# One hybrid decoder layer on eight cores: the next stage's key products between the row transposes and the output products, the meta scores in the ring of three banks, the key transposes among the head projections, and the second layer norm two steps later

## The chip, the cores and the metric

The kernel runs on the 8 cores of one Trainium2 chip, four cores on each of two dies. Every core runs the same program on its own part of the data. The metric is the device time of the slowest core in microseconds (us). A core has a matrix engine (PE in the profile, TensorE; its weight loads are PEld), a vector engine (DVE), an activation engine (ACT), a general engine (POOL), and a queue engine that only issues DMAs here (SP). Engines run their own instruction streams in order and meet through semaphores. PE writes into eight PSUM banks of 128x512 floats; ACT and DVE empty them.

## What is computed

The reference is one inference step of a decoder layer, for a prompt of 16384 tokens and for 128 sample sequences of 8 tokens. Cut to what matters here:

```python
qa, ka, va, hq, hf, hi, hg, ga, gb = split_columns(x @ w_in_l)
o_attn, attn_state = attn_fn(qa, ka, va)             # window 128, meta tokens always visible, learned sinks
q, k, v, log_f = hgrn_gates(hq, hf, hi, lb)
o_hg, hg_state = hgrn_fn(q, k, v, log_f)             # gated linear recurrence, 8 heads of 128x128 state
o_hg = rms_norm(o_hg, norm_g_l) * silu(hg)
merged = sigmoid(ga) * o_attn + sigmoid(gb) * o_hg
x = layer_norm(ALPHA * x + merged @ w_out_l, ln1_g_l, ln1_b_l)
ffn_out, conv_state = conv_ffn(x, conv_buf, w_up_l, conv_w_l, conv_b_l, w_down_l)
x = layer_norm(ALPHA * x + ffn_out, ln2_g_l, ln2_b_l)
```

## The kernel before, in words

Each core takes 2048 prompt tokens in four stages of 512 (stages 1 to 4), and ahead of them a stage 0 with 128 halo tokens and 128 sample tokens. A stage's tokens are worked in four rows of 128 (j = 0 to 3). All weights are in 35 units of 128x4096 (1 MB in bf16), and three buffers (`sb_wbuf`) hold three units at a time; a unit's load is issued two units ahead, once the unit that held the buffer is used up.

One product of a unit is a **pass**: eight matmuls with 128x512 outputs that accumulate in one PSUM bank. `chunk` (line 535) makes passes with the weights as the stationary side, `token_rows` (line 542) those with a row of tokens as the stationary side. `fill` takes the next bank of a ring and waits until the instruction that empties that bank's last occupant has run. The rings are RING_D (banks 0 to 2, all passes of the mixers and the merge), RING_C (banks 3 and 4: attention scores and, before, the meta scores), RING_M (banks 5 to 7: attention outputs, recurrence products, transposes), RING_K (bank 3: key transposes of the recurrence).

The order of the work is one list of steps, written out by `step_order()`. Every engine walks the same list and does its own part of each step, so the list fixes the order on all five engines. After stage 0, each stage st from 1 to 4 has four parts:

- **mixers**: 32 dense passes (`hi`, then the gates `ga`, `hg`, `gb`), and woven between them the attention of the 16 pairs (row j, key head k) and the recurrence. `sc` is a score step: four short matmuls, two exponentials on ACT (line 995), a mask product on DVE (line 1208); `av` is its product with the values (lines 578 to 582), normalised on DVE (1217, 1219). `meta` makes the scores of one row against the 16 meta tokens (line 564, exponentials on line 986). `hga`, `hgo`, `hgu` are scores, outputs and state update of the recurrence; DVE adds the state update (line 1241) and ACT copies the state (line 1018) for the next `hgo`. `ket` transposes one head's keys (line 772, emptied by ACT on line 910). `ln2` of row j of the stage before is done on DVE (lines 1118 to 1128) with its reciprocal root on POOL (1411, 1413), and SP then stores the row (1605).
- **merge**: `mrg` combines both branches of a row on DVE (lines 1290, 1292, 1296), `mtr` transposes it on PE (820) into a bank that ACT empties (1043), `wo` is the output product in two halves (line 542), added to the residual on DVE (1302) from `xtok`, which SP loads in two halves (1526). `ln1` is the first layer norm, `xb` its bf16 copy on ACT (1058), `xtr` the transpose (833) and ACT's copy of it (1063). Woven between are the next stage's key passes `kd`, key/value passes `kv` and query passes `q` (units U_KD, U_KV, U_Q, U_Q + 1).
- **up**: 44 passes of the ConvFFN (352 matmuls), with the convolution on DVE.
- **down**: the head projections `hf`, `hq` of the next stage, and the down products `dn` (line 858), with `lna` and `lnb` of the next stage's recurrence on ACT, DVE and POOL.

Of the kernel before, what the change touches and what calls it, by code (L numbers as in the profile page):

```python
# [61 lines left out]
def step_order():  # L62
# [6 lines left out]
    def put(st, *steps):  # L69
        o.extend((st, s) for s in steps)  # L70

    def rows(st):
        return [0, 1, 2, 3] if st else [3, 4]
# [16 lines left out]
    def queries(half):  # L90
        return [("unit", U_Q + half)], [("q", 4 * half + i) for i in range(4)]
# [24 lines left out]
    def mixers(st):  # L116
# [22 lines left out]
        for n in range(max(len(dense), len(back))):  # L139
            if st > 1 and n % 4 == 0 and n < 16:  # L140
                put(st - 1, ("ln2", n // 4))
            if n < len(dense):
                put(st, *dense[n])
            if n < len(back):
                put(st, *back[n])

    def merge(st, nxt):

        r = rows(st)
        ku, kd, vu, kv = keys(nxt) if nxt else ([], [], [], [])  # L150
        put(st, ("unit", U_O), ("mrg", r[0]), ("mtr", r[0]))
        for n, j in enumerate(r):
            if n + 1 < len(r):
                put(st, ("mrg", r[n + 1]))
            put(st, ("wo", j, 0))
            if nxt:
                put(nxt, *(ku if n == 0 else []), kd[n])
            if n + 1 < len(r):
                put(st, ("mtr", r[n + 1]))
        put(st, ("unit", U_O + 1))  # L160
        for n, j in enumerate(r):
            put(st, ("wo", j, 1), ("ln1", j))
            if nxt:
                put(nxt, *(vu if n == 0 else []), kv[n])
            if n:
                put(st, ("xb", r[n - 1]), ("xtr", r[n - 1]))
        for half in range(2):
            if nxt:
                u, q = queries(half)
                put(nxt, *u, *q)  # L170
            if half == 0:
                put(st, ("xb", r[-1]))
        put(st, ("xtr", r[-1]))
# [23 lines left out]
    def down(st, nxt):  # L197
# [12 lines left out]
        a, b = ln_steps(0), ln_steps(4)  # L210
# [7 lines left out]
        for h in range(4):  # L218
            put(nxt, ("ket", h))
        f_unit(nxt, 2)  # L220
        f_unit(nxt, 3)
# [77 lines left out]
def _build(values, bank_of, final):  # L299
# [46 lines left out]
    with contextlib.ExitStack() as es:  # L346
# [161 lines left out]
        def pe_program():  # L508
# [48 lines left out]
            def meta_scores(st, j):  # L557
                t = T(st)
                jq = row(st, j) * 128
                for h2 in range(2):  # L560
                    hs = slice(h2 * 64, (h2 + 1) * 64)
                    b = fill(RING_C, ("meta", st, j, h2), G["eM"], st, j, h2)
# [159 lines left out]
            for st, s in ORDER:  # L722
# [3 lines left out]
                if kind == "unit":  # L726
                    u = s[1]
# [39 lines left out]
                elif kind == "ket":  # L767
                    h = s[1]
                    b = fill(RING_K if st else RING_M, ("ke", st, h), G["ke"], st, h)
# [965 lines left out]
```

## Time and profile before

| | |
|---|---|
| three runs | 1735.04, 1735.63, 1900.65 us; median 1735.63 |
| the profiled execution | 1737.56 us, span of its slowest core (core 3) 1736.5 us |
| spans of the eight cores | 1716.7 to 1736.5 us |
| granted TensorE clock, mean of a core | 0.892 to 0.900 |
| busy: PE, DVE, ACT, POOL | 1362.1, 964.4, 747.9, 197.8 us |

The times in the trace count from the span's start on core 3. Stages 1 to 4 fill it from about 410 us on: the mixers of stage 3, for instance, run from 1105 to 1211.3, its merge to 1286.7, its up part to 1362.6, its down part to 1434. PE is the engine to read: an idle time in square brackets stands before the instruction that it delayed, with what ended it. The granted clock is 1.00 at TensorE's higher level (2.4 GHz) and 0.5 at its lower one (1.2 GHz); a stretch's value is the mean of the two over time.

### The profile page before, as it was taken

Reading aid. Unit: us, or ns where it says so; the run is one execution under the profiler, and the core shown is the slowest. Engines: PE = TensorE matmul, PEld = TensorE weight load, DVE = VectorE, ACT = ScalarE, POOL = GpSimd, SP = SyncE. Lnnn points to the kernel's source line nnn. Section 1 sums busy time; section 2 is a strip of 40 time slices with the busy share of each in tenths; the row PEclk is TensorE's granted clock in tenths of the full one; section 3 lists DMA queues with packets and bytes.
Section 4 is the critical chain, followed back from the end, with each engine's and each line's share of the span. In section 5 each row is a group of like instructions: output and inputs, shape, how many; then the busy total and the mean of one; then the engine's idle time right before and its main releaser. Section 6 shows DMA issues by size and latency. Waiting matters only on the chain.

```text
span 1736.5 us, 27414 instructions; the slowest of 8 cores (1716.7 to 1736.5 us)
## 1 busy us (share of the span) xinstructions
PE 1362.1 (78%) x8636; PEld 665.8 (38%) x8636; DVE 964.4 (56%) x1941; ACT 747.9 (43%) x1334; POOL 197.8 (11%) x255
## 2 busy tenths in 40 slices
PE   4465753677886899997877999888789997875994
PEld 2242432233443455443433444344334443432442
DVE  1441267354465387565654665666637666665744
ACT  2353233245652465335623544465255444623530
POOL 1120110021030000221210001212000022210001
PEclk9688665698998999998989999999899999986997
DMA  9899988969953333865223443463234432331441
GB/s 165 189 219 207 195 205 263 202 145 170 170 161 115 102 122 127 207 181 146 103 89 137 146 149 142 127 209 145 73 131 164 150 135 85 123 128 55 152 164 73
DMA packets 65437, 259.21 MB, mean 149 GB/s; under 512 B 8226, under 2 KB 29858, under 8 KB 41586
## 3 DMA queue, kind: packets, MB, share of 16 engines
q1 hardware_dynamic: 52482, 211.36, 35.5%
q0 software_dynamic: 12816, 46.11, 18.2%
q8 instruction: 74, 1.21, 0.3%
q14 instruction: 65, 0.53, 0.1%
HBM read 258.57 MB, written 60.45 MB: 184 GB/s over the span
## 4 chain that ended last, share of the span: by engine, by line
PE 59%; DMA 12%; DVE 11%; issue 8%; ACT 7%; POOL 1%; DVEq 0%; ACTq 0%; SPq 0%; POOLq 0%
PE pb L535 29%; PE pb L542 17%; PE pb L858 6%; DMA sb_wbuf<-W 5%; DMA Wb<-sb_wbuf 3%; DMA sb_wbuf<-Wb 3%; DVE sb_stat L1118 2%; DVE sp_gt L1170 1%; PE pb L552 1%; DVE sb_S L1241 1%; DMA ss_kTc<-s 1%; ACT sb_tg L966 1%; ACT sp_kb L1043 1%; POOL sb_rs L1411 1%; ACT sb_xb L1058 1%
## 5 line engine op out<-in xcount | busy, mean ns | idle before, releaser
L535 PE MATMUL pb<-sp_ke,sb_wbuf 128*128 128x512 bf16 x1408 | 313.1, 380 | 4.5 <-ACT sp_ke L1063 4.5
L535 PEld LDWEIGHTS pb<-sp_ke,sb_wbuf 128*128 128x128 bf16 x1408 | 136.1, 98 | 161.2 <-issue 7.2
L542 PE MATMUL pb<-sb_wbuf,sb_xTb 128*128 128x512 bf16 x576 | 143.8, 399 | 8.2 <-ACT sb_v_st L946 4.6
L542 PE MATMUL pb<-sb_wbuf,sp_xTb 128*128 128x512 bf16 x576 | 142.6, 396 | 4.6 <-DMA sb_wbuf<-Wb 4.6
L535 PE MATMUL pb<-sb_xTb,sb_wbuf 128*128 128x512 bf16 x448 | 113.2, 417 | 14.7 <-DMA sb_xTb<-xT 5.5
L966 ACT ACTIVATE sb_tg<-pb 128x512 f32<-128x512 f32 x108 | 64.1, 594 | 117.6 <-PE pb L542 117.3
L1208 DVE TENSOR_TENSOR sb_xe<-sb_xe,sb_masks 128x512 bf16<-128x512 bf16 x136 | 61.2, 468 | 85.2 <-ACT sb_xe L995 82.8
L1080 ACT ACTIVATE sp_rg<-pb 128x512 f32<-128x512 f32 x88 | 52.6, 598 | 127.6 <-PE pb L535 127.6
L535 PE MATMUL pb<-sp_xTb,sb_wbuf 128*128 128x512 bf16 x448 | 106.1, 398 | 0.0
L858 PE MATMUL pb<-sb_wbuf,sb_xe 128*128 128x512 bf16 x448 | 98.3, 379 | 0.0
L542 PE MATMUL pb<-sb_wbuf,sp_kb 128*128 128x512 bf16 x256 | 76.6, 454 | 22.8 <-ACT sp_kb L1043 22.8
L535 PE MATMUL pb<-ss_xTw,sb_wbuf 128*128 128x256 bf16 (+1 forms) x288 | 46.4, 329 | 50.3 <-DMA sb_wbuf<-W 35.7
L1335 DVE SCALAR_TENSOR_TENSOR sp_rg<-sp_rg,sb_cw 128x512 f32<-128x512 f32 (+1 forms) x110 | 73.9, 671 | 19.5 <-ACT sp_rg L1083 17.5
L542 PEld LDWEIGHTS pb<-sb_wbuf,sb_xTb 128*128 128x128 bf16 x576 | 55.0, 102 | 73.5 <-issue 20.4
L542 PEld LDWEIGHTS pb<-sb_wbuf,sp_xTb 128*128 128x128 bf16 x576 | 54.7, 101 | 68.6 <-issue 14.3
L1452 POOL CAST sp_bufA<-sp_gt 128x512 bf16<-128x512 f32 x32 | 27.2, 851 | 465.3 <-DVE sp_gt L1160 465.3
L1337 DVE SCALAR_TENSOR_TENSOR sp_rg<-sp_rg,sb_cw 128x512 f32<-128x512 f32 (+1 forms) x110 | 73.8, 671 | 11.5
L995 ACT ACTIVATE sb_xe<-pb 128x512 bf16<-128x512 f32 x136 | 73.3, 593 | 10.9 <-PE pb L552 10.9
L535 PEld LDWEIGHTS pb<-sb_xTb,sb_wbuf 128*128 128x128 bf16 x448 | 47.0, 106 | 78.4 <-issue 35.4
L542 PE MATMUL pb<-sb_wbuf,ss_xTw 128*128 128x512 bf16 x200 | 56.5, 440 | 18.1 <-DMA sb_wbuf<-W 18.1
L1083 ACT ACTIVATE sp_rg<-pb,sb_cb,sb_cw 128x512 f32<-128x512 f32 x88 | 68.0, 773 | 0.0
L535 PEld LDWEIGHTS pb<-sp_xTb,sb_wbuf 128*128 128x128 bf16 x448 | 45.6, 102 | 57.7 <-issue 10.2
(261 smaller groups left out, 2230.7 us busy)
## 6 DMA issues: line engine op xcount, KB each, us to landing
sb_wbuf<-Wb SPq DMA_DIRECT2D x134, 1024.0 KB, 5.2
sb_wbuf<-W POOLq DMA_DIRECT2D x24, 1024.0 KB, 15.5
Wb<-sb_wbuf SPq DMA_DIRECT2D x24, 1024.0 KB, 11.8
Wb<-W POOLq DMA_DIRECT2D x11, 1024.0 KB, 13.6
sb_xe<-xtok SPq DMA_DIRECT2D x34, 256.0 KB, 5.5
y<-sp_x SPq DMA_DIRECT2D x16, 512.0 KB, 2.9
ss_s0f<-s SPq DMA_DIRECT2D x8, 512.0 KB, 5.7
ss_kTc<-s SPq DMA_DIRECT2D x8, 512.0 KB, 5.7
```

The costliest lines, as they stand in the source:

```text
L535: ins = pe.matmul(pb[b][:, 0:n], lhsT=w[:, k, c4 * 128:(c4 + 1) * 128], rhs=rhs(k), start=(k == 0), stop=(k == 7))
L542: ins = pe.matmul(pb[b][0:m, :], lhsT=lhs(k), rhs=w[:, k, :], start=(k == 0), stop=(k == 7))
L858: ins = pe.matmul(pb[b][:, :], lhsT=t["hT"][m][:, jr:jr + 128], rhs=w[U_DN + 3 * chh + kg][:, kq, :], start=(m == 0), stop=(m == NFF - 1))
L966: act.activation(out=tg[n % 2][:], in_=pb[bank(kind, st, half, j)][:, :], func=AF.Tanh, scale=0.5).then_inc(*G["tg"].up(st, kind, half, j))
L995: act.activation(out=eT[n % 3][:, h2, :], in_=pb[bank("sc", st, j, k, h2)][:, :], func=AF.Exp).then_inc(*G["eT"].up(st, j, k, h2))
L1080: act.activation(out=t["uc"][m % 2][:, 2:514], in_=pb[b][:, :], func=AF.Copy).then_inc(*G["uc"].up(st, m))
L1083: act.activation(out=t["ct"][m % 2][:], in_=pb[b][:, :], func=AF.Identity, scale=cw[:, m, 2:3], bias=cb[:, m:m + 1]).then_inc(*G["ct"].up( ...
L1118: dve.bn_stats(out=stat6[n][:, hh, :], in_=src[:, hh * 512:(hh + 1) * 512]).then_inc(*G["ln_bn"].up(which, st, j, hh))
L1208: ins = dve.tensor_tensor(out=e, in0=e, in1=masks[:, mi:mi + 2, :].unsqueeze(2).broadcast_to([128, 2, 2, 128]), op=ALU.mult)
L1335: dve.scalar_tensor_tensor(out=co, in0=u1, scalar=cw[:, m, 1:2], in1=co, op0=ALU.mult, op1=ALU.add).then_inc(*G["conv1"].up(st, m))
L1337: dve.scalar_tensor_tensor(out=co, in0=u0, scalar=cw[:, m, 0:1], in1=co, op0=ALU.mult, op1=ALU.add).then_inc(*G["conv"].up(st, m))
L1452: pool.tensor_copy(out=t["qq"][:, h, :, :].rearrange("p m (a t) -> p m a t", t=64)[:, :, 0:3:2, :], in_=qv).then_inc(*G["q_d"].up(st, h))
```

## The change

It is made in `step_order()` and in the choice of ring at two places. In the mixers of stages 2 to 4, `ln2` of the stage before stands two steps later (steps 2, 6, 10, 14 of 32 rather than 0, 4, 8, 12). The first two `mrg` of a stage stand after steps 29 and 31 of its mixers. In the merge, the next stage's `kd` pass of a row stands between that row's `mtr` and its `wo`; `xb` and `xtr` stand one to two rows later, and the last two `xtr` among the query passes. The key unit's step comes before the first `wo`. In the down part, the four `ket` that stood in a block each stand between an `hf` and an `hq`. The meta scores and the last four `ket` of a stage take their banks from RING_M. Nothing is computed otherwise.

```diff
@@ mixers(st) @@
-            if st > 1 and n % 4 == 0 and n < 16:
+            if st > 1 and n % 4 == 2 and n < 16:
                 put(st - 1, ("ln2", n // 4))
             if n < len(dense):
                 put(st, *dense[n])
             if n < len(back):
                 put(st, *back[n])
+            if st and n in (29, 31):
+                put(st, ("mrg", (n - 29) // 2))
@@ merge(st, nxt) @@
-        r = rows(st)
-        ku, kd, vu, kv = keys(nxt) if nxt else ([], [], [], [])
-        put(st, ("unit", U_O), ("mrg", r[0]), ("mtr", r[0]))
-        for n, j in enumerate(r):
-            if n + 1 < len(r):
-                put(st, ("mrg", r[n + 1]))
-            put(st, ("wo", j, 0))
-            if nxt:
-                put(nxt, *(ku if n == 0 else []), kd[n])
-            if n + 1 < len(r):
-                put(st, ("mtr", r[n + 1]))
-        put(st, ("unit", U_O + 1))
-        for n, j in enumerate(r):
-            put(st, ("wo", j, 1), ("ln1", j))
-            if nxt:
-                put(nxt, *(vu if n == 0 else []), kv[n])
-            if n:
-                put(st, ("xb", r[n - 1]), ("xtr", r[n - 1]))
-        for half in range(2):
-            if nxt:
-                u, q = queries(half)
-                put(nxt, *u, *q)
-            if half == 0:
-                put(st, ("xb", r[-1]))
-        put(st, ("xtr", r[-1]))
+        if not nxt:
+            put(st, ("unit", U_O), ("mtr", 0))
+            for j in range(4):
+                if j < 2:
+                    put(st, ("mrg", j + 2))
+                put(st, ("wo", j, 0), *([("mtr", j + 1)] if j < 3 else []))
+            put(st, ("unit", U_O + 1))
+            for j in range(4):
+                put(st, ("wo", j, 1), *([("xb", j - 1)] if j else []), ("ln1", j), *([("xtr", j - 1)] if j else []))
+            put(st, ("xb", 3), ("xtr", 3))
+            return
+        ku, kd, vu, kv = keys(nxt)
+        put(st, ("unit", U_O), ("mtr", 0))
+        put(nxt, *ku)
+        for j in range(4):
+            put(nxt, kd[j])
+            if j < 2:
+                put(st, ("mrg", j + 2))
+            put(st, ("wo", j, 0), *([("mtr", j + 1)] if j < 3 else []))
+        put(st, ("unit", U_O + 1), ("wo", 0, 1), ("ln1", 0))
+        put(nxt, *vu, kv[0])
+        put(st, ("wo", 1, 1), ("xb", 0), ("ln1", 1))
+        put(nxt, kv[1])
+        put(st, ("wo", 2, 1), ("xtr", 0), ("xb", 1), ("ln1", 2))
+        put(nxt, kv[2])
+        put(st, ("wo", 3, 1), ("xb", 2), ("ln1", 3))
+        (u0, q0), (u1, q1) = queries(0), queries(1)
+        put(nxt, kv[3], *u0, q0[0])
+        put(st, ("xtr", 1))
+        put(nxt, *q0[1:])
+        put(st, ("xtr", 2), ("xb", 3))
+        put(nxt, *u1, *q1[0:3])
+        put(st, ("xtr", 3))
+        put(nxt, q1[3])
@@ down(st, nxt) @@
-        for h in range(4):
-            put(nxt, ("ket", h))
-        f_unit(nxt, 2)
-        f_unit(nxt, 3)
+        for i in (2, 3):
+            put(nxt, ("unit", U_F + i))
+            for h in (2 * i, 2 * i + 1):
+                put(nxt, ("hf", h), ("ket", h - 4), ("hq", h))
@@ meta_scores @@
-                    b = fill(RING_C, ("meta", st, j, h2), G["eM"], st, j, h2)
+                    b = fill(RING_M, ("meta", st, j, h2), G["eM"], st, j, h2)
@@ pe_program, kind == "ket" @@
-                    b = fill(RING_K if st else RING_M, ("ke", st, h), G["ke"], st, h)
+                    b = fill(RING_K if st and h < 4 else RING_M, ("ke", st, h), G["ke"], st, h)
```

Three places show what it does to the order on an engine. The first is PE at the start of the merge of stage 3: `sb_mb` is the merged row that is transposed, `sp_kb` its transpose as the output product reads it, `sp_xTb` the next stage's tokens. Before:

```order
L542 MATMUL pb<-sb_wbuf,sb_xTb 128x512 x56
L820 MATMUL pb<-sb_ident,sb_mb 128x128 x8
L542 MATMUL pb<-sb_wbuf,sp_kb 128x512 x8
L535 MATMUL pb<-sp_xTb,sb_wbuf 128x512 x8
L820 MATMUL pb<-sb_ident,sb_mb 128x128 x8
```

And in the changed kernel, whose lines are numbered 11 higher here:

```order
L553 MATMUL pb<-sb_wbuf,sb_xTb 128x512 x56
L831 MATMUL pb<-sb_ident,sb_mb 128x128 x8
L546 MATMUL pb<-sp_xTb,sb_wbuf 128x512 x8
L553 MATMUL pb<-sb_wbuf,sp_kb 128x512 x8
L831 MATMUL pb<-sb_ident,sb_mb 128x128 x8
```

The key pass has moved from behind the output product to between it and the transpose that the output product reads.

The second is SP's queue in the same merge, from the last weight loads of the mixers on; `sb_xe<-xtok` are the residual's halves. Before:

```order
L1526 DMA sb_xe<-xtok 128x512 x4
L1514 DMA sb_wbuf<-Wb 128x4096
L1526 DMA sb_xe<-xtok 128x512
L1514 DMA sb_wbuf<-Wb 128x4096
L1526 DMA sb_xe<-xtok 128x512 x3
```

And in the changed kernel, where the fourth row is the four second halves:

```order
L1525 DMA sb_wbuf<-Wb 128x4096 x4
L1537 DMA sb_xe<-xtok 128x512 x4
L1525 DMA sb_wbuf<-Wb 128x4096 x2
L1537 DMA sb_xe<-xtok 128x512 x4
L1525 DMA sb_wbuf<-Wb 128x4096 x2
```

The load of the key/value unit has moved ahead of the second half of row 0, so all four second halves now stand behind it.

The third is DVE in the middle of the mixers of stage 4: rows that read `sb_stat` and `sb_mv` are `ln2`, `sb_ATs` is the mask product of the recurrence's scores, `sb_S` the state update. Before:

```order
L1118 BN_STATS sb_stat<-sp_x 128x6 x2
L1120 BN_AGGR sb_mv<-sb_stat 128x2
L1122 SCALAR_TENSOR_TENSOR sp_x<-sp_x,sb_mv,sb_lnp 128x1024
L1128 SCALAR_TENSOR_TENSOR sp_x<-sp_x,sb_rs,sb_lnp 128x1024
L1227 TENSOR_TENSOR sb_ATs<-pb,sb_masks 128x512 x2
L1208 TENSOR_TENSOR sb_xe<-sb_xe,sb_masks 128x512 x2
L1217 RECIPROCAL sb_rden<-pb 128x4
L1219 TENSOR_TENSOR sp_rg<-pb,sb_rden 128x256
L1241 SCALAR_TENSOR_TENSOR sb_S<-sb_S,sb_dec,pb 128x128 x8
```

And in the changed kernel:

```order
L1238 TENSOR_TENSOR sb_ATs<-pb,sb_masks 128x512 x2
L1219 TENSOR_TENSOR sb_xe<-sb_xe,sb_masks 128x512 x2
L1228 RECIPROCAL sb_rden<-pb 128x4
L1230 TENSOR_TENSOR sp_rg<-pb,sb_rden 128x256
L1129 BN_STATS sb_stat<-sp_x 128x6 x2
L1131 BN_AGGR sb_mv<-sb_stat 128x2
L1133 SCALAR_TENSOR_TENSOR sp_x<-sp_x,sb_mv,sb_lnp 128x1024
L1139 SCALAR_TENSOR_TENSOR sp_x<-sp_x,sb_rs,sb_lnp 128x1024
L1252 SCALAR_TENSOR_TENSOR sb_S<-sb_S,sb_dec,pb 128x128 x8
```

The layer norm stood ahead of the mask product, and now stands directly ahead of the state update.

## Rows read from the trace of the kernel before

**Rows 1.** The page's first line.

```profile
span 1736.5 us, 27414 instructions; the slowest of 8 cores (1716.7 to 1736.5 us)
```

**Rows 2.** PE's waits: total us, times, longest.

```profile
PE pb L833 <- ACT sb_xb L1058: 49.0, 15, 8.3
...
PE pb L552 <- ACT sb_eM L986: 31.6, 17, 5.7
PE pb L820 <- DVE sb_mb L1296: 26.9, 7, 5.9
...
PE pb L542 <- ACT sp_kb L1043: 22.8, 16, 1.5
PE pb L578 <- DVE sb_xe L1208: 16.3, 10, 5.0
...
PE pb L772 <- ACT sp_ke L910: 10.7, 11, 1.2
PE pb L772 <- ACT sb_xe L995: 7.3, 11, 0.9
...
PE pb L637 <- ACT sp_x L1009: 6.1, 12, 1.1
...
PE pb L621 <- DVE sb_ATs L1227: 6.1, 3, 2.1
```

**Rows 3.** Stretches of core 3: length, busy by engine, granted clock, DMA share, GB/s.

```profile
518.00:597.00 79.00, 54.91 (x261) 24.94 (x262) 36.77 (x41) 24.67 (x40) 0.00 (x0) 0.87 0.34 115
...
956.50:1032.40 75.90, 75.90 (x352) 34.43 (x353) 52.59 (x109) 40.16 (x67) 0.00 (x0) 1.00 0.45 151
...
1105.00:1211.30 106.30, 88.97 (x722) 43.62 (x719) 66.45 (x149) 59.86 (x108) 23.98 (x28) 0.94 0.53 160
1211.30:1286.70 75.40, 51.47 (x258) 23.60 (x258) 36.69 (x41) 25.17 (x41) 0.00 (x0) 0.91 0.30 104
...
1536.60:1598.00 61.40, 28.81 (x131) 13.38 (x131) 36.51 (x41) 15.99 (x22) 0.00 (x0) 0.69 0.19 69
```

**Rows 4.** PE in the merge of stage 3: start, length, instruction, idle before.

```profile
1216.86 1.01 PE L820 MATMUL pb<-sb_ident,sb_mb 128*128 128x128 bf16 x8 [5.49 <-DVE sb_mb L1296]
1219.24 3.57 PE L542 MATMUL pb<-sb_wbuf,sp_kb 128*128 128x512 bf16 x8 [1.37 <-ACT sp_kb L1043]
...
1227.59 1.89 PE L542 MATMUL pb<-sb_wbuf,sp_kb 128*128 128x512 bf16 x8 [1.47 <-ACT sp_kb L1043]
...
1245.72 1.89 PE L542 MATMUL pb<-sb_wbuf,sp_xTb 128*128 128x512 bf16 x8 [1.73 <-DMA sb_wbuf<-Wb]
```

**Rows 5.** DVE in the merge of stage 3.

```profile
1208.83 0.69 DVE L1190 SCALAR_TENSOR_TENSOR sp_gt<-sb_tg,sp_gt 128x512 bf16<-128x512 f32 x1 [0.87 <-ACT sb_tg L966]
...
1212.89 1.22 DVE L1290 TENSOR_TENSOR sp_rg<-sp_rg,sp_gt 128x1024 f32<-128x1024 bf16 x1
...
1216.82 1.23 DVE L1290 TENSOR_TENSOR sp_rg<-sp_rg,sp_gt 128x1024 f32<-128x1024 bf16 x1
...
1244.09 0.69 DVE L1302 SCALAR_TENSOR_TENSOR sp_x<-sb_xe,pb 128x512 f32<-128x512 f32 x1 [2.76 <-PE pb L542]
...
1249.76 0.68 DVE L1302 SCALAR_TENSOR_TENSOR sp_x<-sb_xe,pb 128x512 f32<-128x512 f32 x1
...
1253.70 1.28 DVE L1128 SCALAR_TENSOR_TENSOR sp_x<-sp_x,sb_rs,sb_lnp 128x1024 f32<-128x1024 f32 x1 [0.17 <-DVE sp_x L1122]
```

**Rows 6.** SP's queue in that merge: the key/value unit's load.

```profile
1240.61 0.33 SPq L1514 DMA_DIRECT2D sb_wbuf<-Wb  x1
```

**Rows 7.** Line 1526, the residual's halves: issue to landing.

```profile
DMA to landing us min/median/max: 2.3/5.5/16.6
```

**Rows 8.** PE in the down part of stage 2, behind the four `ket`.

```profile
1069.79 16.46 PE L535 MATMUL pb<-sb_xTb,sb_wbuf 128*128 128x512 bf16 x64
```

**Rows 9.** DVE at the start of the mixers of stage 3: first and last of an `ln2`.

```profile
1110.31 1.28 DVE L1118 BATCH_NORM_STATS2 sb_stat<-sp_x 128x6 f32<-128x512 f32 x2
...
1114.20 1.28 DVE L1128 SCALAR_TENSOR_TENSOR sp_x<-sp_x,sb_rs,sb_lnp 128x1024 f32<-128x1024 f32 x1 [0.90 <-POOL sb_rs L1413]
```

## The prediction

> **What bounds the kernel now.** I read four views in this order. The page's first line gives the frame: a span of 1736.5 us on the slowest of eight cores that lie within 20 us of each other [rows 1]. The sum is made against the profiled execution's own 1737.56 us, which is 1.9 us above the median of 1735.63. Second, PE by stretches [rows 3]: in the up part it is busy for all of 75.9 us at clock 1.00, so a pass of eight matmuls costs 75.9 / 352 x 8 = 1.73 us. In a merge it is busy for 51.5 of 75.4 us, in the mixers for 89.0 of 106.3, in the last merge for 28.8 of 61.4, and in all three the clock is under 1. So PE bounds the up and down parts, and in mixers and merges PE is held up by short chains through ACT and DVE. Third, PE's waits by releaser [rows 2], which name those chains: PE waits for the bf16 copy ahead of a transpose (49.0 us), for the meta scores' exponentials (31.6), for the merged row (26.9), for the transposed row (22.8), for the masked scores (16.3). Fourth, PE and DVE in one merge [rows 4, 5]: there the reader sees that the pass behind a long wait runs at half speed, 3.57 us for eight matmuls of which the next of its kind takes 1.89 (1.73 until the next can start).
>
> **The three merges with a next stage.** I walk stage 3, from the end of its dense passes at 1211.3 to 1286.7 [rows 3].
>
> First half, up to the first key/value pass: 1245.7 - 1211.3 = 34.4 us now [rows 4]. One `mrg` takes DVE 1216.82 - 1212.89 = 3.93 us [rows 5]. The first may now start when the gate of step 29 is done, 1208.83 + 0.6 = 1209.4, and is done at 1213.4; so the first transpose starts 2.1 us after the dense passes rather than 5.5 [rows 4]. Then PE has a key pass (1.73) to cover ACT's 1.4 to 1.5 us copy, so the four waits of that kind go. What is late next is DVE: four `mrg` (15.7), two gates (1.2) and one residual addition (0.6) behind 1209.4 end at 1226.9; the last transpose, the addition that frees its key pass's bank (0.6), and two passes put the end of `wo(3,0)` at 1231.2. Only then may the key/value unit be loaded, into the output unit's buffer. That took 1245.7 - 1240.6 = 5.1 us [rows 4, 6], so the first `kv` starts at 1236.3, 25.0 us behind the dense passes. Here the change also costs: only one pass stands in front of that load now, not two, so PE's wait of 1.73 grows to 3.4. Gain of this half: 34.4 - 25.0 = 9.4 us.
>
> Second half, 1286.7 - 1245.7 = 41.0 us now. PE has 15 passes (26.0) and four transposes of 0.44 (1.8): 27.8 us. The second half of row 0's residual is issued behind the 1 MB load, and the first layer norm needs it. The lower bound is no delay at all (PE's pass ends at 1233), the upper one the longest landing, 16.6 us [rows 7] behind 1231.5, which is 1248. I take 1237.3, one us behind the weight load that it follows on the same queue. Then DVE works through four rows: 5.7 us for the first (1249.76 - 1244.09) and 5.2 for each other (1249.76 to 1254.98) [rows 5], ending at 1258.7. PE's passes fit between, with waits that I find at the first transpose (1.2), two banks that DVE frees late (0.7, 0.4), two that ACT frees late because it stands at the next row's statistics or copy (0.8, 0.9), and the last transpose's copy (1.6), for which PE waits ahead of the last query pass: 5.6 us. 27.8 + 5.6 = 33.4, a gain of 7.6.
>
> Together 17.0 without slow passes. A stretch with waits of 2.1 and 3.4 us will not keep clock 1.00; I charge three passes at the lower level, 3 x (3.57 - 1.73) = 5.5, and write 5. So this merge gains 12, that of stage 2 the same, and that of stage 1, which takes 79.0 [rows 3], 15.7. **Three merges: -40 us** (bounds: 0 and 10 us of slow passes each, the late residual adding up to 10 each: -25 to -55).
>
> **The last merge**, 61.4 us with 28.8 busy [rows 3]. Nothing is woven in, so it is the DVE chain. The four `mrg`, gates and addition end 15.6 us behind the dense passes as above; the last transpose with its copy (2.3) and the passes `wo(3,0)` and `wo(0,1)` (3.5) make 21.4. Then come four rows of residual and layer norm, 5.7 + 3 x 5.2 = 21.3, since `xb` of a row now stands ahead of the next row's `ln1` on ACT, where it waited for that row's statistics (the longest wait of 8.3 us [rows 2]), and PE's next output product no longer comes late for DVE. The last copy, transpose and copy take about 3, one slow pass 1.8: 47.5. That is 14 less; I take 13 for joints that I don't see. **-13 us** (-8 to -16).
>
> **The key transposes in the down part.** Each of three blocks of four `ket` has three waits for ACT's copy of the one bank; 9 of the 11 waits of 10.7 us [rows 2] are these, 8.7 us, and each transpose's last 0.16 us no longer stands alone (+1.7). The 64 matmuls behind the block of stage 2 take 16.46 us where 8 passes are 13.8 [rows 8]: slow ones behind the waits, 2.6 us there and about half of that in the other two. Between an `hf` and an `hq` the copy is hidden by a pass of 1.73 us. **-14 us** (-10 to -16).
>
> **The mixers.** Meta scores in RING_M free RING_C for the scores: the 31.6 us of waits for `eM` go, and with the last four `ket` in RING_M the 7.3 us that these waited [rows 2]. With `ln2` two steps later the first masks are no longer behind it, and the mask product of the recurrence comes ahead of it: of 16.3 and 6.1 us, and of the 6.1 for ACT's copies behind them [rows 2], I count all as gone, 67 us in all. But `ln2` holds DVE for 1114.20 + 1.28 - 1110.31 = 5.2 us [rows 9] wherever it stands. At step 2 the masks come 1.2 and 1.3 us late, at step 6 by 3.2. At steps 10 and 14 it stands ahead of the state update: ACT waits in order for that update, so the next gate's and score's activations are 4 us late, and banks of RING_M that meta scores, recurrence and outputs now share come free later. Walking steps 10 to 18 I find 10.1 us of such waits. That is 15.8 in each of stages 2 to 4, 47, and 5 in stage 1, which has no `ln2`: 52. **-15 us** (from +12, if each stage loses 9 more in those rings, to -35).
>
> `mrg` at steps 29 and 31 delays two gates on DVE by 3.9 us each; ACT has their buffers free and PE's banks are freed by ACT, so nothing waits for it but the chain above. Storing `ln2` two steps later no longer holds back a weight load on SP's queue, and nothing waited for it. Stage 0 keeps its order but for a ring: nothing.
>
> **Sum:** -40 - 13 - 14 - 15 = -82: 1737.6 - 82 = 1655.6 for such an execution, and 1654 for the median.
>
> **A rule against it.** In the up part all the work is dense and the granted clock is 1.00 for 75.9 us at 216 ns a matmul [rows 3]; the other seven cores run the same program at the time. So denser merges should run at the higher level too.
> The Trainium skill (TensorE: Matmul & The Clock Gate, Seeing it yourself) says that once three cores of a die run dense matmuls the whole die is held to 13/16 of its clock. By that rule the 72 passes that grow denser would take 16/13 of 1.73 us, an estimate of 29 us more, and the time would be 1683. The trace disagrees: its densest stretch shows 1.00.
>
> **The rivals.**
> - *The rings and DVE take the mixers' gain back* (0.20). PE's waits only change their name: RING_M carries six kinds of occupant, and DVE has 66 of 106 us busy there and now stands ahead of the state update. For it: ACT and DVE are in order, and `ln2` does not shrink. Against: 67 us of waits go by name. Then the mixers give 0 and the merges 4 us less each: 1654 + 15 + 12 = 1681.
> - *The clock comes back as well* (0.14). If no wait is long enough to lower it, the 15 us charged to merges go, and the mixers' 0.94 [rows 3] rises a little: 1630. For it: 1.89 us follows the 1.47 and 1.73 us waits [rows 4]. Against: 3.4 us stay.
> - *Slower: the clock stays low through the merges* (0.03). Many waits near 1 us, spread evenly, in place of few long ones. A pass at the lower level costs 1.84 us more; all 72 of three merges would be +132, giving 1786. From 44 more slow passes than I charge it is slower than before. The last merge, at 0.69 with sparse work [rows 3], speaks for it; the merge of stage 3 at 0.91 with a third of its time idle speaks against.
> - *It does nothing* (0.03): the same chains through the same buffers set the pace whatever stands between: 1736. Against it: the 22.8 us for the transposed row have a pass beside them now.
>
> **The numbers.** My forecast (0.60) is 1654, its own range 1638 to 1670. The range for 8 in 10 takes in most of the first two rivals: 1628 to 1688. Two per cent, 35 us, is about what a measurement of this kernel can tell from no change. Faster by more needs under 1701: forecast and first two rivals, 0.93 with what of them lies beyond taken off; within 2 per cent 0.05; slower 0.02.
>
> **What would show it.** Right: the wait of transposed rows gone from PE's list; a merge of stage 3 of 60 to 65 us; the first merged row awaited 2 us; the key/value load awaited 3 to 4; the last merge under 50; no waits between `ket`; the `eM` waits gone while waits for the state update and for mask products in the mixers appear; mixers of 101 to 103. Wrong: merges over 70 (then DVE or the late residual), mixers over 106, or a clock under 0.87 in the merges.

## The result, and the profile after

The changed kernel takes 1661.86 us (median of four executions, 1655.27 to 1668.1) where 1654 was forecast. The ratio to the kernel before is 0.9576, with a 95% interval of 0.9513 to 0.9639: 74 us, or 4.2%, faster. Now and then an execution of any of these kernels ran with one die at a lower clock; all ratios leave such executions out, so some medians of the kernel before and of experiments lie above what their ratios say.

The page of the changed kernel, span and busy time:

```profile
span 1661.0 us, 27414 instructions; the slowest of 8 cores (1638.8 to 1661.0 us)
...
PE 1340.7 (81%) x8636; PEld 658.0 (40%) x8636; DVE 962.6 (58%) x1941; ACT 743.7 (45%) x1334; POOL 204.8 (12%) x255
```

PE's waits in it (total us, times, longest), to be laid beside [rows 2]; line numbers are 11 higher:

```profile
PE pb L589 <- DVE sb_xe L1219: 23.1, 13, 3.1
...
PE pb L844 <- ACT sb_xb L1069: 17.9, 7, 5.5
...
PE pb L831 <- DVE sb_mb L1307: 13.2, 7, 3.3
PE pb L553 <- DMA sb_wbuf<-Wb: 12.5, 3, 5.7
PE pb L563 <- ACT sb_xe L1006: 7.9, 6, 4.3
PE pb L648 <- ACT sp_x L1020: 7.9, 16, 2.0
PE pb L610 <- DVE sb_S L1252: 7.7, 11, 1.5
PE pb L575 <- DVE sp_x L1362: 6.8, 6, 3.0
...
PE pb L575 <- DVE sp_rg L1230: 6.0, 3, 2.3
...
PE pb L553 <- ACT sp_kb L1054: 5.5, 4, 1.4
```

The chains of a merge have shrunk: the wait for the bf16 copy fell from 49.0 to 17.9 us, for the merged row from 26.9 to 13.2, for the transposed row from 22.8 to 5.5. The 31.6 us for `eM` are gone. But the wait for the masked scores (DVE's `sb_xe`) rose from 16.3 to 23.1, and waits for the state update (`sb_S`), for attention outputs (`sp_rg`) and for down additions (DVE's `sp_x`) are new. These four stand in the mixers.

Stretches, as in [rows 3]: the mixers of stage 3, its merge, its up part; then the last merge:

```profile
1058.20:1165.50 107.30, 89.54 (x720) 43.38 (x718) 67.52 (x150) 59.19 (x108) 25.34 (x28) 0.94 0.58 159
1165.50:1223.80 58.30, 47.99 (x257) 22.55 (x258) 34.99 (x41) 24.59 (x40) 0.00 (x0) 0.97 0.36 132
1223.80:1313.60 89.80, 89.80 (x418) 40.70 (x417) 58.01 (x117) 45.55 (x75) 0.00 (x0) 1.00 0.42 153
...
1472.60:1520.50 47.90, 24.96 (x128) 12.08 (x129) 35.05 (x41) 15.96 (x22) 0.00 (x0) 0.74 0.26 90
```

The merge fell from 75.4 to 58.3 us and the last one from 61.4 to 47.9, while the mixers took 107.3 instead of 106.3. The third row holds the up part and the eight head projections behind it. The table adds up the whole span of each profile's slowest core, cut at the same instructions in both traces (us):

| | before | after | difference | forecast |
|---|---|---|---|---|
| up to stage 1's first meta score | 416.0 | 420.4 | +4.4 | 0 |
| mixers of stage 1, from there | 101.8 | 98.3 | -3.5 | -11.5 |
| mixers of stages 2, 3, 4 | 107.3, 106.1, 102.6 | 105.7, 107.3, 106.1 | +3.1 | -3.5 |
| three merges with a next stage | 79.5, 75.8, 75.3 | 61.1, 58.6, 58.3 | -52.6 | -40 |
| last merge | 60.6 | 47.9 | -12.7 | -13 |
| three down parts | 65.3, 59.0, 57.7 | 60.6, 52.9, 52.9 | -15.6 | -14 |
| the rest | | | +1.4 | 0 |
| span | 1736.5 | 1661.0 | -75.5 | -82 |

The sum came close by luck: two terms missed in opposite directions. The merges gave 13 us more than forecast, the mixers 15 less.

### The profile page after: what moved, and what is told of

It reads as the page before. It is cut to its first block, busy times and chain, and to the rows that moved or that the text cites. A ratio compares the mean times of both kernels' runs of the same rounds, so it can differ in the third digit from the quotient of the medians.

```text
span 1661.0 us, 27414 instructions; the slowest of 8 cores (1638.8 to 1661.0 us)
## 1 busy us (share of the span) xinstructions
PE 1340.7 (81%) x8636; PEld 658.0 (40%) x8636; DVE 962.6 (58%) x1941; ACT 743.7 (45%) x1334; POOL 204.8 (12%) x255
## 4 chain that ended last, share of the span: by engine, by line
PE 53%; DMA 17%; DVE 13%; issue 8%; ACT 5%; POOL 2%; DVEq 1%; ACTq 0%; SPq 0%; POOLq 0%
PE pb L546 30%; PE pb L553 11%; PE pb L869 7%; DMA Wb<-W 6%; DMA sb_wbuf<-W 4%; DVE sb_stat L1129 2%; DMA sb_wbuf<-Wb 2%; DVE sb_S L1252 2%; DMA metakv<-sb_kv 1%; POOL sb_rs L1422 1%; DMA sb_xTb<-cwv 1%; ACT sb_tg L977 1%; ACT sb_xe L1006 1%; DMA ss_s0f<-s 1%; DMA hs<-ss_s0f 1%
## 5 line engine op out<-in xcount | busy, mean ns | idle before, releaser
L546 PE MATMUL pb<-sb_xTb,sb_wbuf 128*128 128x512 bf16 x448 | 108.2, 400 | 21.1 <-DMA sb_wbuf<-Wb 6.5
L1219 DVE TENSOR_TENSOR sb_xe<-sb_xe,sb_masks 128x512 bf16<-128x512 bf16 x136 | 62.2, 477 | 85.4 <-ACT sb_xe L1006 83.1
L1091 ACT ACTIVATE sp_rg<-pb 128x512 f32<-128x512 f32 x88 | 52.6, 598 | 128.0 <-PE pb L546 128.0
L869 PE MATMUL pb<-sb_wbuf,sb_xe 128*128 128x512 bf16 x448 | 98.3, 379 | 0.0
L1348 DVE SCALAR_TENSOR_TENSOR sp_rg<-sp_rg,sb_cw 128x512 f32<-128x512 f32 (+1 forms) x110 | 73.8, 671 | 11.5
L553 PE MATMUL pb<-sb_wbuf,sp_kb 128*128 128x512 bf16 x256 | 64.7, 402 | 5.7 <-ACT sp_kb L1054 5.5
## 6 DMA issues: line engine op xcount, KB each, us to landing
sb_wbuf<-W POOLq DMA_DIRECT2D x24, 1024.0 KB, 15.8
Wb<-sb_wbuf SPq DMA_DIRECT2D x24, 1024.0 KB, 12.8
```

The source lines that it names most:

```text
L546: ins = pe.matmul(pb[b][:, 0:n], lhsT=w[:, k, c4 * 128:(c4 + 1) * 128], rhs=rhs(k), start=(k == 0), stop=(k == 7))
L553: ins = pe.matmul(pb[b][0:m, :], lhsT=lhs(k), rhs=w[:, k, :], start=(k == 0), stop=(k == 7))
L869: ins = pe.matmul(pb[b][:, :], lhsT=t["hT"][m][:, jr:jr + 128], rhs=w[U_DN + 3 * chh + kg][:, kq, :], start=(m == 0), stop=(m == NFF - 1))
L1091: act.activation(out=t["uc"][m % 2][:, 2:514], in_=pb[b][:, :], func=AF.Copy).then_inc(*G["uc"].up(st, m))
L1219: ins = dve.tensor_tensor(out=e, in0=e, in1=masks[:, mi:mi + 2, :].unsqueeze(2).broadcast_to([128, 2, 2, 128]), op=ALU.mult)
L1348: dve.scalar_tensor_tensor(out=co, in0=u0, scalar=cw[:, m, 0:1], in1=co, op0=ALU.mult, op1=ALU.add).then_inc(*G["conv"].up(st, m))
```

## Where the time went: two readings of the traces

PE in the merge of stage 3 (start, length, instruction, idle before):

```profile
1167.54 0.78 PE L831 MATMUL pb<-sb_ident,sb_mb 128*128 128x128 bf16 x8 [2.04 <-DVE sb_mb L1307]
1168.11 3.44 PE L546 MATMUL pb<-sp_xTb,sb_wbuf 128*128 128x512 bf16 x8
1171.38 1.89 PE L553 MATMUL pb<-sb_wbuf,sp_kb 128*128 128x512 bf16 x8
...
1190.24 1.89 PE L553 MATMUL pb<-sb_wbuf,sp_xTb 128*128 128x512 bf16 x8 [3.54 <-DMA sb_wbuf<-Wb]
```

The dense passes end at 1165.5. The first merged row is awaited 2.04 us (forecast 2.1), the first key/value pass starts 24.7 us later (25.0), and the load is awaited 3.54 (3.4). One pass runs at the lower clock level (3.44 us), and the pass behind the 3.54 us wait does not (1.89 us).

DVE in the mixers of stage 3: an `ln2` and the mask product behind it.

```profile
1085.76 1.28 DVE L1129 BATCH_NORM_STATS2 sb_stat<-sp_x 128x6 f32<-128x512 f32 x2
...
1089.64 1.28 DVE L1139 SCALAR_TENSOR_TENSOR sp_x<-sp_x,sb_rs,sb_lnp 128x1024 f32<-128x1024 f32 x1 [0.90 <-POOL sb_rs L1424]
1090.84 0.75 DVE L1219 TENSOR_TENSOR sb_xe<-sb_xe,sb_masks 128x512 bf16<-128x512 bf16 x2
```

And PE in the same mixers, at their start and behind that mask:

```profile
1062.86 0.40 PE L575 MATMUL pb<-sp_bufA,sb_kT_meta 64*32 64x256 bf16 x4 [2.97 <-DVE sp_x L1362]
...
1091.74 0.28 PE L589 MATMUL pb<-sb_v_st,sb_xe 128*128 128x65 bf16 x4 [2.93 <-DVE sb_xe L1219]
```

The layer norm holds DVE from 1085.8 to 1090.8, the mask behind it comes late, and PE waits 2.9 us. PE's first row shows a wait that the prediction did not have: the meta scores, now in RING_M, want a bank that the last down products filled and DVE empties late.

Two theories for the mixers follow. **Theory A**: they lose their gain to `ln2` as one block of 5 us on DVE, wherever it stands. **Theory B**: the chains through ACT and DVE hold them whatever the order. The rings and the merges need their own tests. Each experiment below states its own A and B.

## Experiments

Each ratio is to the kernel before on the same chip; the interval is in brackets. "Mixers" is the sum of stages 2, 3 and 4 on the slowest core of the profile (316.0 before, 319.1 after); the median over the eight cores of the same profile lies within 3 us of each such sum. Only the lines of `step_order()` and of the rings are shown, or the place that matters.

**Only the new merge**, on the kernel before (`merge()` and the two `mrg` in the mixers):

```diff
+            if st and n in (29, 31):
+                put(st, ("mrg", (n - 29) // 2))
```

> The kernel before with only the new merge, the two mrg in the mixers included. Theory A (the comparison of the traces: 18.4, 17.2 and 17.0 us in the three merges, 12.7 in the last): 1737.6 - 65 = 1672, merges of 58 to 61 us. Theory B (the prediction's sizes: 40 + 13): 1684, merges of 63. Theory C (part of the merges' gain is owed to the other parts of the change, by a shorter backlog of DVE when a merge starts): 1690 or more.

Measured 0.9645 [0.9602, 0.9688]; merges of 60.1, 58.5, 58.0 and 48.0 us, as theory A had them. Its down parts are 65.6, 57.6, 57.9, about as before, so the 15 us there belong to the `ket` that now stand among the head projections. Its mixers are 314.3: two early `mrg` cost nothing in them.

**`ln2` back at its place:**

```diff
-            if st > 1 and n % 4 == 2 and n < 16:
+            if st > 1 and n % 4 == 0 and n < 16:
```

> The changed kernel with ln2 back at steps 0, 4, 8, 12 of the mixers; all else as changed. Theory A (a layer norm holds DVE for 5.2 us in one block, and wherever it stands PE waits behind it; at steps 10 and 14 it stands ahead of the state update, which is the dearer place): in stages 2 to 4 the waits behind steps 10 to 18 (8.0 us in stage 3 of the changed kernel) and those for the masks at steps 2 and 6 (5.3) go, and the old ones for a mask and a mask product (5.2 and 2.0 in stage 3 before) come back: 6 us less in each of three stages, 1644 us, and at least not slower than the changed kernel's 1662. Theory B (the two steps are what the mixers needed, as the prediction counted all the old waits as gone): 1662 + 3 x 7 = 1683.

Measured 0.9559 [0.9528, 0.9591], the same as the change; mixers 316.9. It is neither 18 us faster nor 21 slower. Two steps this way or that only choose who waits: that they were what the mixers needed (B here) is out, and A's walk overrated the place.

**The rings back:**

```diff
-                    b = fill(RING_M, ("meta", st, j, h2), G["eM"], st, j, h2)
+                    b = fill(RING_C, ("meta", st, j, h2), G["eM"], st, j, h2)
-                    b = fill(RING_K if st and h < 4 else RING_M, ("ke", st, h), G["ke"], st, h)
+                    b = fill(RING_K if st else RING_M, ("ke", st, h), G["ke"], st, h)
```

> The changed kernel with the meta scores back in RING_C and all ket of stages 1 to 4 back in RING_K. Theory A (the rings only trade waits: in stage 3 of the changed kernel meta scores wait 3.2 us for the down part's additions and 2.8 us for recurrence and attention outputs, where before they made the scores wait 6.4 us and the ket 1.5): about 2 us per stage come back, 1670, between 1662 and 1675. Theory B (the rings are where the mixers' forecast gain lay, 31.6 + 7.3 us of waits): 1662 + 39 = 1700. Theory C (in stage 1 the changed kernel lost by them): faster in stage 1 by 4 us, so 1665 in sum.

Measured 0.9560 [0.9521, 0.9598]; mixers 314.6, stage 1 102.1 against 98.3. The 31.6 us of waits for `eM` are back by name (31.4), and the mixers of stages 2 to 4 are not longer: in the changed kernel the rings gave nothing but 3.8 us in stage 1.

**`ln2` in three parts**, of the same work, each a step of its own. DVE no longer waits in place for POOL's reciprocal root (0.90 us in the row above):

```diff
+LN2_AT = {n: (("ln2s", "ln2x", "ln2")[i % 3], i // 3) for i, n in enumerate((1, 2, 3, 4, 5, 6, 7, 9, 11, 13, 15, 17))}
-            if st > 1 and n % 4 == 2 and n < 16:
-                put(st - 1, ("ln2", n // 4))
+            if st > 1 and n in LN2_AT:
+                put(st - 1, LN2_AT[n])
```

> The changed kernel with each ln2 of stages 1 to 3 cut into three steps on DVE (statistics 1.5 us, centring 1.3, scaling 1.3) that stand after steps 1, 2, 3 / 4, 5, 6 / 7, 9, 11 / 13, 15, 17, so that other DVE work stands between them, and the reciprocal root of POOL (0.9 us) is not waited for in place. Same work in sum. Theory A (the block's length is the cost: DVE is idle 1.2 us in each step of attention, and a mask has 0.7 us to spare): of the 13.3 us of waits per stage behind ln2 all but 2 go: 11 x 3 = 33 less, 1629. Theory B (PE in the mixers is held up by chains through ACT and DVE whatever the order, and pieces spread the same wait over more steps): 1655 to 1668.

Measured 0.9377 [0.9339, 0.9414], 1629.82 us, where A had 1629. DVE in the mixers of stage 3, with one part of an `ln2` between two masks:

```profile
1065.13 0.92 DVE L1227 TENSOR_TENSOR sb_xe<-sb_xe,sb_masks 128x512 bf16<-128x512 bf16 x2 [0.23 <-ACT sb_xe L1010]
1065.96 0.17 DVE L1236 RECIPROCAL sb_rden<-pb 128x4 f32<-128x4 f32 x1
1066.24 0.42 DVE L1238 TENSOR_TENSOR sp_rg<-pb,sb_rden 128x256 bf16<-128x256 f32 x1
1066.59 1.28 DVE L1147 SCALAR_TENSOR_TENSOR sp_x<-sp_x,sb_rs,sb_lnp 128x1024 f32<-128x1024 f32 x1
1068.82 0.92 DVE L1227 TENSOR_TENSOR sb_xe<-sb_xe,sb_masks 128x512 bf16<-128x512 bf16 x2 [0.95 <-ACT sb_xe L1010]
```

One part of 1.28 us fits in the gap between two masks, and DVE still waits 0.95 us for ACT before the next. Mixers of stage 2:

```profile
753.90:846.80 92.90, 84.99 (x720) 42.15 (x718) 68.23 (x149) 58.70 (x108) 20.25 (x28) 0.98 0.45 136
```

DVE is as busy as in the change (68 us) and the stretch is 12.8 us shorter: 9.5 of it are waits (17.3 to 7.8), 3.1 are slow passes that went with them (PE busy 88.1 to 85.0). In all three stages 319.1 became 284.3. No run separates the shorter pieces from their later places and from the 0.90 us for POOL that went with them.

**Without `ln2`** in stages 1 to 3: this kernel leaves out the normalisation of these rows on DVE and POOL, and SP stores them as they are. DVE's part:

```diff
+                    if st in (1, 2, 3):
+                        return
                     dve.wait_ge(*G["res2"].at(st, 1, j))
```

> The changed kernel with the second layer norm of stages 1 to 3 left out on DVE and POOL (the rows are stored without it). It bounds what ln2 costs there at all. Theory A (its block of 5.2 us is the cost, 13.3 us of PE's waits per stage, and as three parts it costs nearly nothing): 1662 - 40 = 1622, no more than 8 below the kernel with the three parts. Theory B (DVE's load itself, 16 us more per stage, also costs in three parts): 15 us or more below the kernel with the three parts, 1615 or less.

Measured 0.9281 [0.9253, 0.9309], 1614 us; mixers 272.9. So the block costs 46 us in three stages and the parts 11 (284.3 - 272.9). By its time this is B, 16 us below the three parts; by the mixers it lies between the two, since the rest of the 16 stands outside them, 4.4 us of it ahead of stage 1. The parts are cheaper than the block, but not free.

**The last `lnb` behind the down products**, on the kernel with the three parts:

```diff
-                if n % 2 and b:
+                if (n % 2 if g < 5 else n == 3) and b:
```

> The kernel with ln2 in three parts, and the last lnb of each down part behind the four down products of the last unit on every engine, not between the second and the third. Theory A (the meta scores' wait of 3.3 us at the start of the mixers is for down additions that stand behind lnb's 3.2 us on DVE; in RING_M the meta scores met a bank that RING_C did not have to wait for): that wait falls under 0.5 us in stages 2 to 4, 1630 - 8 = 1622. Theory B (lnb then stands in front of the first mask instead, and the wait only changes its name): 1627 to 1632, with a wait for a mask of about 2 us in its place.

Measured 0.9305 [0.9266, 0.9345]; mixers 279.6 against 284.3. The time is 0.7% below that of the three parts, but the two intervals overlap at their ends. PE's wait at the start of stage 3:

```profile
1046.37 0.29 PE L579 MATMUL pb<-sp_bufA,sb_kT_meta 64*32 64x256 bf16 x4 [0.25 <-DVE sp_x L1371]
```

The first mask is then awaited 1.27 us: in stage 3 A's wait went and part of it came back, as B had it. In stage 2 more came back, and it is a block again:

```profile
755.91 0.38 PE L593 MATMUL pb<-sb_v_st,sb_xe 128*128 128x65 bf16 x4 [5.25 <-DVE sb_xe L1227]
```

There the `ln2` of stage 0's row still stands in one piece, now right behind `lnb` (DVE from 749.8 to 755.0), and all eight cores show that wait.

**Early `mrg`, and `wo(1,1)` ahead of the first key/value pass**, again on the kernel with the three parts:

```diff
-            if st and n in (29, 31):
-                put(st, ("mrg", (n - 29) // 2))
+            if st and n in (28, 29):
+                put(st, ("mrg", n - 28))
...
-        put(nxt, *vu, kv[0])
-        put(st, ("wo", 1, 1), ("xb", 0), ("ln1", 1))
-        put(nxt, kv[1])
-        put(st, ("wo", 2, 1), ("xtr", 0), ("xb", 1), ("ln1", 2))
-        put(nxt, kv[2])
-        put(st, ("wo", 3, 1), ("xb", 2), ("ln1", 3))
+        put(nxt, *vu)
+        put(st, ("wo", 1, 1))
+        put(nxt, kv[0])
+        put(st, ("xb", 0), ("ln1", 1), ("wo", 2, 1))
+        put(nxt, kv[1])
+        put(st, ("xtr", 0), ("xb", 1), ("ln1", 2), ("wo", 3, 1))
+        put(nxt, kv[2])
+        put(st, ("xb", 2), ("ln1", 3))
```

> The kernel with ln2 in three parts, with the first two mrg after steps 28 and 29 rather than 29 and 31, and with wo(1,1) ahead of the first kv pass, each kv one place later. Theory A (what is left of a merge's waits is the first merged row, 2.0 us, and the key/value load, 3.4 us, which has one pass to cover it): the first falls to 0.6, the second to 1.7, the slow passes behind them may go: 4 us in each of three merges and 1 in the last, 1630 - 13 = 1617. Theory B (DVE bounds the first half of the merge, four mrg behind each other, so that later transposes wait for their rows what the first one saves): 1626 to 1631, with waits for mb at the third and fourth transpose.

Measured 0.9358 [0.9328, 0.9389]; merges 62.4, 60.3, 59.2 (core 5, at the higher clock), last 45.6. The first merged row of stage 3 is awaited 0.81 us and two later ones 0.46 and 0.87, so the 2.04 us were spread and not saved: B. **Both edits:**

> Both of the two edits before, on the kernel with ln2 in three parts. If they touch different waits they add up: 1630 - 8 - 13 = 1609. If only one of them works, 1617 to 1622; if neither, 1630.

Measured 0.9332 [0.9284, 0.9379], merges 61.2, 60.5, 59.4: the merge edit gave nothing. PE in the merge of stage 3:

```profile
1168.03 1.89 PE L559 MATMUL pb<-sb_wbuf,sp_kb 128*128 128x512 bf16 x8 [3.52 <-DMA sb_wbuf<-Wb]
```

The waiting pass is `wo(1,1)` itself (`sp_kb`): I had left the key/value unit's step, at which PE waits for its load, ahead of it. **Put behind it:**

```diff
-        put(nxt, *vu)
         put(st, ("wo", 1, 1))
-        put(nxt, kv[0])
+        put(nxt, *vu, kv[0])
```

> The kernel with ln2 in three parts, the last lnb behind the down products and the early mrg, with the step of the key/value unit now behind wo(1,1). In the run before it stood ahead of wo(1,1), so wo(1,1) stood behind PE's wait for that unit's load (3.5 us, no pass to cover it but one). Theory A: the load is then covered by two passes, its wait falls to 1.7 us and the merges to 57, 2.5 us less in each than there: 1623.5 - 7 = 1616, and 1610 where stage 1 has no long wait. Theory B (DVE's four mrg, three residuals and layer norms bound the merge): later waits for DVE's residuals grow by what the load's falls, and merges stay at 59 to 60.

Measured 0.9364 [0.9329, 0.9400]; merges 61.7, 61.2, 59.3. PE in the merge of stage 3:

```profile
1168.89 1.89 PE L558 MATMUL pb<-sb_wbuf,sp_xTb 128*128 128x512 bf16 x8 [1.72 <-DMA sb_wbuf<-Wb]
...
1176.08 3.57 PE L558 MATMUL pb<-sb_wbuf,sp_xTb 128*128 128x512 bf16 x8 [3.58 <-DVE sp_x L1322]
```

The load is awaited 1.72 us as A said, but the next wait is 3.58 us for DVE: B. DVE tells why, at the addition of row 0's second half of the residual:

```profile
1169.59 0.69 DVE L1322 SCALAR_TENSOR_TENSOR sp_x<-sb_xe,pb 128x512 f32<-128x512 f32 x1 [5.08 <-DMA sb_xe<-xtok]
```

The residual's half is on the queue behind the 1 MB load. The changed kernel has the same wait (5.20 us at 1190.97). **Residual first**, which undoes that one consequence of the change on SP, for rows 0 to 2:

```diff
-                    if i + NWB - 1 < len(UNITS) and UNITS[i + NWB - 1] not in CAST:
+                    if i + NWB - 1 < len(UNITS) and UNITS[i + NWB - 1] not in CAST and not (u == U_KD and st > 1):
                 elif kind == "wo" and s[2] == 0:
+                    if 0 < st < NST - 1 and s[1] == 3:
+                        load(INDEX[st + 1, U_KD] + NWB - 1)
                     load_tokens(st, s[1], 1)
```

> The kernel of the run with the key/value unit's step behind wo(1,1) (ln2 in three parts, last lnb behind the down products, early mrg), with one change on SP's queue: the second halves of the residual of rows 0 to 2 are issued ahead of the key/value unit's load, and that load ahead of row 3's half. There DVE waited 5.1 us for row 0's second half, which was issued behind the 1 MB load, and PE behind it 3.6 us for a bank (the late residual that the prediction put 1 us behind the weight load). Theory A (the late residual holds DVE's second chain, and DVE holds PE): DVE's wait goes, its chain of four layer norms starts 4 to 5 us earlier, PE's wait of 3.6 us goes, three merges of 55 to 57 us instead of 59 to 61: 12 us faster, ratio to the kernel before 0.929 rather than 0.9364, about as the best so far or better. Theory B (PE's passes and the wait for the key/value load bound the merge, DVE has room): PE's waits only move to the key/value load or to later banks, merges of 58 to 60, ratio 0.933 or more.

Measured 0.9293 [0.9263, 0.9323]; merges 56.2, 56.3, 55.3: A. The same DVE instruction:

```profile
1151.59 0.69 DVE L1322 SCALAR_TENSOR_TENSOR sp_x<-sb_xe,pb 128x512 f32<-128x512 f32 x1 [1.04 <-PE pb L558]
```

**Early `mrg` in stage 4 alone**, on the kernel with the last `lnb` behind:

```diff
-            if st and n in (29, 31):
-                put(st, ("mrg", (n - 29) // 2))
+            first = (28, 29) if st == NST - 1 else (29, 31)
+            if st and n in first:
+                put(st, ("mrg", first.index(n)))
```

> The kernel with ln2 in three parts and the last lnb behind the down products, with mrg after steps 28 and 29 in stage 4 alone, whose merge has no next stage. Theory A (the last merge is one DVE chain from the first mrg on): it falls by the 1.2 us of the first merged row and up to 2 more, 45.5 to 46.5 us against 47.1 to 48.5: 1 to 2 us faster than the kernel with both other edits. Theory B: DVE's later gates take it back, no difference.

Measured 0.9310 [0.9288, 0.9332]. The last merge takes 47.4 us on the slowest core, where the two kernels without the edit have 48.5 and 47.1. Its median over the eight cores is 46.5, theirs are 48.3 and 47.1. A difference of 1 us or so is too small for the times to tell, and this one stays open.

**The rings back once more**, now without the block:

> The kernel with ln2 in three parts and the last lnb behind the down products, with the meta scores back in RING_C and all ket of stages 1 to 4 back in RING_K. Theory A (once ln2 no longer delays DVE and the down additions come early, RING_M has room, and the waits for eM, 6.4 us per stage, and for ket, 1.5, are what the rings save): its mixers are 5 us longer in each of stages 2 to 4 and 4 us in stage 1: 19 us slower than with the rings of the change, 1636. Theory B (as in the changed kernel with one block per ln2, where the old rings gave mixers 1.5 us shorter in stages 2 to 4 and 3.8 us longer in stage 1): the same within 3 us.

Measured 0.9430 [0.9397, 0.9463], on the same chip as 0.9310: 1.3%, 21 us slower. The mixers are 297.1 against 275.7 to 279.6, and the wait for `eM` is back in PE's list:

```profile
PE pb L567 <- ACT sb_eM L1001: 31.6, 17, 6.0
```

This is A. So the rings are worth some 20 us where `ln2` is in parts, and next to nothing where it is a block. The four sums show it: 319.1 with the new rings and 314.6 with the old where `ln2` is a block; about 278 and 297.1 where it is in parts. The reason is argued from the names of the waits and not shown: with DVE late, banks of RING_M that DVE empties (state update, attention outputs) come late too and take back what `eM` gave.

## Why the prediction was right and wrong

- **Merges.** The walk was right: 24.7 us for the first half (25.0), 33.6 for the second (33.4), the late residual at 25.5 (26.0). The slow passes were mis-sized: 5 us were charged in each merge, and one slow pass, 1.7 us, is seen in that of stage 3. So the 12 us forecast for a merge were 17. A wait of 3.54 us did not slow the pass behind it here, one of 3.44 us did in the kernel with the three parts (3.57 us for that pass), and here the slow pass stands behind a wait of only 2.04 us.
- **Last merge, down parts.** -12.7 for -13, -15.6 for -14: as worked out. No wait between `ket` is left in the down parts.
- **Mixers: the step that failed.** -15 us were forecast, -0.4 measured. The step is the balance of 67 us of waits struck against 52 put back. The prediction's own signs say the same: its mixers were to be 101 to 103 us, with over 106 as a sign of being wrong, and they were 105.7, 107.3 and 106.1.
  - More than half of the miss, 8.0 of 14.6 us, is stage 1, which has no `ln2`. Of 15.8 us of waits behind its first meta score, 5 were to be left, and 12.4 were. Its first scores still wait 4.3 us, because ACT stands in the exponentials of `lnb`: in both traces they end 4.8 us behind the start of that first meta score. The 5.75 us for `eM` there had been that backlog under another name.
  - In stage 3, 17.3 us of waits were struck almost whole and 15.8 put in their place. Of these, step 2 was 2.3 (1.2 and 1.3), step 6 2.9 (3.2), steps 10 to 18 8.0 (10.1). But the start of the stage brought 3.2 us for down additions that nobody had walked, 1.0 us of the old waits stayed, and 17.5 us stand there now.
  - The slow passes that go with waits were not counted: PE's busy time in stage 4 rose from 85.4 to 88.6 us.
- **The rivals.** "The rings and DVE take the mixers' gain back" is what happened in the mixers. It was given 0.20 and a time of 1681, because it also took 12 us off the merges, which they did not lose. "The clock comes back as well" is what happened in the merges, which gave back most of the 15 us charged to them; it did not happen in the mixers (granted clock 0.95, 0.94, 0.95 against 0.92, 0.94, 0.97). That 1662 lies near 1654 is these two against each other.
- **The clock.** It was granted at 0.94 to 0.97 in the merges and 1.00 in up and down, of 2.4 GHz. The Trainium skill (TensorE: Matmul & The Clock Gate, Seeing it yourself) has a die with three or more cores in dense matmuls held to 13/16 of its clock. Here eight cores run them, and the up part shows 1.00 for 89.8 us: this trace disagrees, as did that of the kernel before. But one execution on record agrees on one die. The profile of the kernel with early `mrg` has the up part of stage 3 on core 1 and on core 5, of the other die, as follows:

```profile
1232.40:1341.60 109.20, 109.20 (x417) 45.25 (x416) 57.98 (x117) 45.64 (x75) 0.00 (x0) 0.81 0.35 126
1198.50:1288.30 89.80, 89.80 (x418) 40.70 (x417) 57.98 (x117) 45.52 (x75) 0.00 (x0) 1.00 0.42 153
```

The same matmuls took 109.2 us at 0.81, which is 13/16, and 89.8 us at 1.00. What decides between the two no run here shows. The prediction could set the limit aside for executions like the one it read, but not for all.
- **What bounds it.** The Trainium skill (Perfetto Trace Analysis, Identifying the Most-Contended Engine) has the most-contended engine optimised first, and judges TensorE by the share of its weight loads and of its peak and not by its matmul busy time. In the changed kernel PE's weight loads take 40% of the span, its matmuls 81%, and DVE is busy 58%. None of these shares names what gave most: cutting DVE's `ln2` in three, with no work removed from any engine, gave 33 us. The lever was the order on an engine that is idle four tenths of the time, and the gaps on PE named it.

The fastest complete kernel that came of it (`ln2` in three parts, last `lnb` behind, early `mrg`, the unit step behind `wo(1,1)`, residual first) stands at 0.9293, 1611 us median, against 0.9576 for the change. Its interval overlaps those of 0.9305 and 0.9310, so that it is the fastest rests on its merges, about 3 us shorter each.

## What to carry to other kernels

A wait struck from the list is not time gained: ask which in-order engine's backlog it was, for that backlog may show under the next name. A long block on such an engine should be cut into pieces shorter than the idle time between the operations that PE waits for, before it is moved about; here the worth of a bank ring showed only once that was done. And when a step moves past others, its DMA moves past theirs on the queue too.

## What the runs showed of the hardware

On the slowest core of two of the fourteen profiles, PE lost 11.1 and 13.4 us in one place of stage 1, and core 3 of the changed kernel lost 10.3 us there. ACT waited for POOL, and POOL's queue for a conversion of weights between two places in DRAM, which waits for the one before it. POOL in the kernel with both edits:

```profile
484.51 0.58 POOL L1464 DMA_DIRECT2D Wb<-W  x1 [12.04 <-DMA Wb<-W]
```

The start of stage 1 lies between 411.0 and 424.5 us in the same fourteen, whose steps ahead of it are the same but for a ring; in the changed kernel's one profile it lies between 399.6 and 420.4 us over the eight cores. That is more than several of the terms above, and the +4.4 us of the table's first row is no more than that, so kernels can only be compared stage by stage. In the mixers of stage 3 two of them show a gap of PE that no other engine ended (3.98 and 4.26 us), the others none; what it is stays open.
